# Final norm moved into the last MLP, output projection by token tile with the MLP's first norms inside it

## The chip, the cores and the metric

The kernel runs on the 8 cores of one Trainium2 chip, one sequence of the batch per core, with no traffic between cores. The time is the device time of the slowest core in microseconds (us). A core has five engines that run their own instruction streams and meet at semaphores: PE (TensorE, matmuls), DVE (VectorE), ACT (ScalarE), POOL (GpSimd) and SP (SyncE). Here POOL and SP mostly issue DMA transfers: POOL the weights (queue q0 in the profile), SP the activations, scratch tensors and the output (queue q1). Mutual order between engines exists only where one waits for another's semaphore.

## The reference, cut to what matters

```python
for l in range(2):                                   # D_MODEL = 1024, SEQ = 2048, D_FF = 4096
    sh1, sc1, g1, sh2, sc2, g2 = split(silu(c) @ ada_w[l] + ada_b[l])
    h = rmsnorm(x, norm1_g[l]) * (1 + sc1) + sh1
    ...                                              # four mixers, gates
    merged = einsum(gates, proj)                     # (2048, 1024)
    x = x + g1 * (merged @ w_out[l])                 # output projection
    h2 = rmsnorm(x, norm2_g[l]) * (1 + sc2) + sh2    # the MLP's norm
    x = x + g2 * (square(relu(h2 @ w_ff1[l])) @ w_ff2[l])
return rmsnorm(x, final_g)                           # final norm
```

rmsnorm(x, g) is x / sqrt(mean(x*x) + eps) * g over the 1024 channels of a token.

## The kernel before, in words

Per core the residual x lies in SBUF as `xT`: channels on the 128 partitions, 8 chunks of 128 channels, 2048 tokens along the free dimension, in float32. Tokens are worked on in 4 tiles (tt) of 512. Each engine's program is written out by hand, in order; `wait_ge(flag, event)` waits until that event of another engine has happened. Most weights have two or three buffers, and their loads wait until PE has used the buffer.

**Gates and branch projections** (`pe_merge`, `pe_tile`). 128 tiles t (32 pairs of channel chunk and branch, 4 token tiles each), with side pieces between them. In layer 0, 40 of the side pieces are "mod": products of the conditioning vector with the adaLN weights (PE L805), for which POOL loads four 256 KB blocks per piece (`adaw`, L1953), each piece's load waiting until PE has done the piece before. The last two, numbers 38 and 39, are used at tiles 122 and 124. In `pool_program` they are issued after the loop over t, and the weights of the output projection after them (`wout`, L2040).

**Output projection** (end of `pe_merge`, L884; `dve_merge`, L1843). For each of 8 output chunks `do`, and within it for each of 4 token tiles, PE adds up 8 matmuls of 128x128 by 128x512 in a PSUM bank, and DVE adds gate times the result to the old x, which SP has brought back from DRAM (`xin`, L2282, one channel chunk of 2048 tokens, 1 MB, two buffers). `wob` has two buffers of one chunk of W_out, 256 KB. All engines then meet at `join(..., ("merge", l))`.

**The MLP's first norms** (`pe_rms`, `act_rms_*`, `dve_rms`). Token tiles 0 and 1 are normalised after that join. For one tile: ACT squares x (one instruction over 128x4096, L960), PE sums over channels by 8 matmuls with a matrix of ones (L541), ACT takes logarithm and exponential (L967, L969) so that each partition has the inverse root, DVE scales chunk by chunk (L1386), ACT adds the shift and writes bf16 `h2` (L975). Tiles 2 and 3 are normalised inside the MLP.

**MLP.** Four passes p (two halves of the tokens by two halves of D_FF). In each, 32 groups g of 8 matmuls (L917, PSUM banks 2 to 4; ACT L1339 squares, DVE L1895 applies the relu and writes bf16 `f1`), then 16 groups o of 16 matmuls (L930, banks 5 and 6), whose results DVE adds into `xT` (L1909). o counts channel chunk first and token tile inside it. In layer 0, work for layer 1 is dealt out among these groups on ACT, DVE, PE, POOL and SP. `w2b` has three buffers. Another join follows.

**Final norm.** For each token tile: square (ACT L1361), sum (PE L943, 8 matmuls of 128x512), logarithm and exponential (L1365, L1367), 8 DVE products of 128x512 into `yn` (L1923), 32 transposes of 128x128 float32 on PE (L953) into PSUM, copies to `otok` by ACT (L1373) and DVE (L1930), and 4 stores of 512 KB by SP (L2298). `otok` has two buffers.

Of the kernel before, what the change touches and what calls it, by code (L numbers as in the profile page):

```python
# [87 lines left out]
def weights_in(nc):  # L88
# [3 lines left out]
    pm_d = dram_in("pm", [128, 20 * 128])  # L92
    Wd = []
# [22 lines left out]
    return x_d, cb_d, pm_d, Wd  # L116
# [6 lines left out]
def plan_sbuf(A):  # L123
# [201 lines left out]
    B.xin = [words(ut_top + 1024, L), B.a2]  # L325
    A.top = ut_top + 3072
    B.wob = [A.bf16(8 * 128).rearrange("p (k n) -> p k n", k=8) for _ in range(2)]
# [13 lines left out]
    A.top = top  # L341
    B.osq = A.bf16(8 * 512).rearrange("p (c t) -> p c t", c=8)
    B.ort = A.f32(512)
    B.yn = A.f32(8 * 512).rearrange("p (c t) -> p c t", c=8)
    B.otok = [A.f32(D), A.f32(D)]
# [3 lines left out]
def emit_program(table):  # L349
    nc = bass.Bass("TRN2", target_bir_lowering=False)  # L350
    x_d, cb_d, pm_d, Wd = weights_in(nc)
# [12 lines left out]
    with ExitStack() as st:  # L364
# [122 lines left out]

        o_pe = flag("o_pe")
        o_act = flag("o_act")
        o_dve = flag("o_dve")  # L490
        o_out = [flag(f"o_out{i}", 16) for i in range(2)]
# [43 lines left out]

        def pe_rms(P, l, which, tt, R):
# [23 lines left out]
        def pe_prep(P, l, q, s):  # L560
# [3 lines left out]
            for i in range(2 * (s - 3), 2 * (s - 2)) if 3 <= s <= 6 else []:  # L564
# [3 lines left out]
                elif q > 0:  # L568
                    P.wait_ge(a_k, l, q - 1) if i == 0 else P.wait_ge(a_bt, l, q - 1, 7)
                elif l > 0:  # L570
                    P.wait_ge(joined["dve"], ("merge", 0))
# [211 lines left out]

        def gate_bank(t):
# [81 lines left out]
        def pe_merge(P, l):  # L866
# [4 lines left out]
            for do in range(8):  # L871
                P.wait_ge(wo_in[do % 2], l, do)
                for tt in range(4):
                    i = do * 4 + tt
                    if i >= 4:
                        P.wait_ge(m_x, l, i - 4)
                    elif i >= 2:
                        P.wait_ge(m_sig, l, 123 + i)
# [3 lines left out]
                    for kc in range(8):  # L882
                        P.wait_ge(m_mrg, l, kc, tt)
                        mm = pe.matmul(banks[(4, 5, 2, 0)[i % 4]], lhsT=B.wob[do % 2][:, kc, :], rhs=B.mrg[kc][:, tt * 512:(tt + 1) * 512], start=kc == 0, stop=kc == 7)  # L884
                    mm.then_inc(m_mm.sem, m_mm.mark(l, "out", i))

        def pe_program(pe):
# [9 lines left out]
            for l in range(DEPTH):  # L897
# [5 lines left out]
                join(P, "pe", ("merge", l))  # L903
                pe_rms(P, l, 1, 0, B.f_rms)
                pe_rms(P, l, 1, 1, B.f_rms)
                for p in range(4):
                    hf = p // 2
                    for fc in range(16):
                        fi = p * 4 + fc // 4
                        P.wait_ge(w1_in[fi % 2], l, fi)  # L910
                        for t2 in range(2):
                            g = (p * 16 + fc) * 2 + t2
                            P.wait_ge(h_ok, l, 1, hf * 2 + t2)
                            if g >= 3:
                                P.wait_ge(f_dve, l, "f1", g - 3)
                            for kc in range(8):
# [4 lines left out]
                    for do in range(8):  # L921
                        di = p * 8 + do
                        P.wait_ge(w2_in[di % 3], l, di)
                        for t2 in range(2):
                            o = di * 2 + t2
                            if o >= 2:
                                P.wait_ge(f_dve, l, "x", o - 2)
                            for fc in range(16):
                                P.wait_ge(f_dve, l, "f1", (p * 16 + fc) * 2 + t2)
                                mm = pe.matmul(banks[5 + o % 2], lhsT=B.w2b[di % 3][:, fc, :], rhs=B.f1[:, fc, t2 * 512:(t2 + 1) * 512], start=fc == 0, stop=fc == 15)  # L930
                            mm.then_inc(f_mm.sem, f_mm.mark(l, "x", o))
                            if o == 17:
                                pe_rms(P, l, 1, 2, B.f_rms)
                            if o == 22:
                                pe_rms(P, l, 1, 3, B.f_rms)
                            if l + 1 < DEPTH and o % 16 == 0:
                                pe_prep(P, l + 1, p, 7)
                join(P, "pe", ("mlp", l))

            for tt in range(4):  # L940
                P.wait_ge(o_act, "sq", tt)
                for c in range(8):
                    mm = pe.matmul(banks[0], lhsT=B.onesb, rhs=B.osq[:, c, :], start=c == 0, stop=c == 7)  # L943
                mm.then_inc(o_pe.sem, o_pe.mark("sum", tt))
                P.wait_ge(o_dve, "yn", tt)
                for n4 in range(4):
                    n = tt * 4 + n4
                    for cg in range(2):
                        bank = banks[2 + (n * 2 + cg) % 4]
                        if n >= 2:  # L950
                            P.wait_ge(o_act if cg == 0 else o_dve, "ot", n - 2)
                        for c4 in range(4):
                            tr = pe.transpose(out=bank[:, c4 * 128:(c4 + 1) * 128], in_=B.yn[:, cg * 4 + c4, n4 * 128:(n4 + 1) * 128], identity=B.ident)  # L953
                        tr.then_inc(o_pe.sem, o_pe.mark("tr", n, cg))
# [16 lines left out]
        def act_rms_h(P, l, which, tt, R, hT, col):  # L971
            off = 24 if which == 1 else 0
            for c in range(8):
# [333 lines left out]
        def act_program(act):  # L1307
# [11 lines left out]
            for l in range(DEPTH):  # L1319
# [5 lines left out]
                join(P, "act", ("merge", l))  # L1325
                act_rms_sq(P, l, 1, 0, B.f_rms)
                act_rms_rt(P, l, 1, 0, B.f_rms)
                act_rms_sq(P, l, 1, 1, B.f_rms)
# [1091 lines left out]
```

## Time and profile before

| | us |
|---|---|
| runs shown | 3141.96, 3181.74, 2934.88 (median 3141.96) |
| profiled execution, its own time | 2939.01 |
| span of its slowest core (core 4) | 2937.1 |
| span of its fastest core (core 2) | 2906.3 |
| PE busy, core 4 | 2510.1 (85%) |
| DVE busy, core 4 | 1591.3 (54%) |
| ACT busy, core 4 | 1211.3 (41%) |

The span runs from a core's first instruction to its last. The shares are averages over stages; in which stage which engine is the limit has to be read from the stage itself. All rows below are of core 4.

### The profile page before, as it was taken

The numbers are of one execution on the slowest core, as the hardware profiler recorded it, in microseconds if no ns is written. First come the engines' busy times: TensorE is split into PE (matmuls) and PEld (weight loads), VectorE is DVE, ScalarE is ACT, GpSimd is POOL, SyncE is SP. The second block draws the span as 40 slices with busy tenths as digits, with TensorE's granted clock in tenths as the row PEclk, the third lists the DMA queues.
The fourth block names the chain that finished last, engine by engine and source line by source line (L and its number), as shares of the span: only waits on it lengthen the run. The fifth ranks groups of instructions, "written<-read, shape, count | busy, mean of one in ns | idle before, by whom it ended". The sixth has DMA issues, their size and how long they took to land.

```text
span 2937.1 us, 36195 instructions; the slowest of 8 cores (2906.3 to 2937.1 us)
## 1 busy us (share of the span) xinstructions
PE 2510.1 (85%) x11853; PEld 1140.6 (39%) x11853; DVE 1591.3 (54%) x2064; ACT 1211.3 (41%) x1674; POOL 337.7 (11%) x551
## 2 busy tenths in 40 slices
PE   4458878999989969989995888898989979999983
PEld 2223453333333424434442444343434424444442
DVE  5377667577744446656553465757765432333323
ACT  4666553666611042343226455466662040421203
POOL 1152010222223000000000001000000000000000
PEclk8678879999999979999997889999999989999986
DMA  9555562445455435554747744232223434334422
GB/s 256 178 140 136 151 165 60 125 115 138 119 172 162 138 62 102 103 100 70 134 98 177 165 132 103 58 68 35 61 41 83 120 57 87 58 72 70 81 44 107
DMA packets 173478, 318.84 MB, mean 109 GB/s; under 512 B 43816, under 2 KB 95856, under 8 KB 167152
## 3 DMA queue, kind: packets, MB, share of 16 engines
q0 software_dynamic: 62720, 159.68, 28.7%
q1 hardware_dynamic: 108272, 152.65, 17.4%
q10 hardware_dynamic: 2304, 4.20, 0.4%
q8 instruction: 101, 1.65, 0.2%
q14 instruction: 81, 0.66, 0.1%
HBM read 359.08 MB, written 70.35 MB: 146 GB/s over the span
## 4 chain that ended last, share of the span: by engine, by line
PE 67%; DVE 11%; ACT 8%; DMA 7%; issue 6%; SPq 0%; DVEq 0%; POOL 0%; ACTq 0%; POOLq 0%
PE ps L917 15%; PE ps L930 14%; PE ps L835 12%; PE ps L851 5%; PE ps L819 4%; PE ps L884 3%; DMA arena<-x 2%; PE ps L805 2%; PE ps L680 2%; DVE arena L1386 2%; PE ps L684 2%; ACT arena L975 1%; DVE arena L1679 1%; DMA arena<-adaw 1%; PE ps L594 1%
## 5 line engine op out<-in xcount | busy, mean ns | idle before, releaser
L835 PE MATMUL ps<-arena 128*128 128x512 bf16 x2048 | 494.9, 385 | 4.4 <-DMA arena<-wbr 4.4
L917 PE MATMUL ps<-arena 128*128 128x512 bf16 x2048 | 457.9, 385 | 26.9 <-ACT arena L975 16.9
L930 PE MATMUL ps<-arena 128*128 128x512 bf16 x2048 | 450.7, 381 | 14.4 <-DVE arena L1909 14.4
L1339 ACT ACTIVATE arena<-ps 128x512 f32<-128x512 f32 x256 | 152.7, 598 | 421.5 <-PE ps L917 381.9
L1206 ACT ACTIVATE arena<-ps,arena 128x512 f32<-128x512 f32 x256 | 175.0, 688 | 340.2 <-PE ps L835 338.1
L917 PEld LDWEIGHTS ps<-arena 128*128 128x128 bf16 x2048 | 200.9, 98 | 278.8 <-issue 46.4
L835 PEld LDWEIGHTS ps<-arena 128*128 128x128 bf16 x2048 | 198.7, 98 | 268.8 <-issue 42.0
L930 PEld LDWEIGHTS ps<-arena 128*128 128x128 bf16 x2048 | 199.6, 98 | 260.8 <-issue 23.6
L1895 DVE SCALAR_TENSOR_TENSOR arena<-ps,arena 128x512 bf16<-128x512 f32 x256 | 176.7, 691 | 208.7 <-ACT arena L1339 201.1
L851 PE MATMUL ps<-arena 128*128 128x512 bf16 x1024 | 265.1, 381 | 0.0
L1708 DVE SCALAR_TENSOR_TENSOR arena<-arena,ps 128x512 f32<-128x512 f32 x192 | 131.6, 685 | 243.8 <-PE ps L851 206.4
L1909 DVE SCALAR_TENSOR_TENSOR arena<-ps,arena 128x512 f32<-128x512 f32 x128 | 96.0, 752 | 270.0 <-PE ps L930 269.8
L851 PEld LDWEIGHTS ps<-arena 128*128 128x128 bf16 x1024 | 99.0, 98 | 132.2 <-issue 16.3
L1386 DVE SCALAR_TENSOR_TENSOR arena<-arena 128x512 f32<-128x512 f32 x128 | 90.7, 750 | 103.5 <-ACT arena L969 55.3
L819 PE MATMUL ps<-arena 128*128 128x512 bf16 x512 | 120.9, 378 | 2.1 <-DVE arena L1732 1.2
L884 PE MATMUL ps<-arena 128*128 128x512 bf16 x512 | 111.5, 378 | 3.4 <-DMA arena<-wout 2.3
L1953 POOL DMA_DIRECT2D arena<-adaw x160 | 85.9, 552 | 218.1 <-PE ps L805 182.3
L1942 POOL DMA_DIRECT2D arena<-wgate x64 | 34.7, 543 | 660.0 <-PE ps L851 660.0
L1704 DVE SCALAR_TENSOR_TENSOR arena<-arena,ps 128x512 f32<-128x512 f32 x64 | 44.4, 694 | 116.8 <-PE ps L851 95.6
L960 ACT ACTIVATE arena<-arena 128x4096 bf16<-128x4096 f32 x16 | 57.9, 3618 | 119.2 <-SPq L495 61.3
L1253 ACT ACTIVATE arena<-ps,arena 128x512 f32<-128x512 f32 x128 | 86.3, 686 | 49.8 <-DVE arena L1804 37.6
L594 PE MATMUL ps<-arena 128*128 128x512 bf16 x256 | 70.0, 439 | 36.4 <-ACT arena L982 25.6
(223 smaller groups left out, 3321.3 us busy)
## 6 DMA issues: line engine op xcount, KB each, us to landing
arena<-adaw POOLq DMA_DIRECT2D x160, 256.0 KB, 4.3
arena<-wff POOLq DMA_DIRECT2D x32, 1024.0 KB, 10.7
arena<-wff POOLq DMA_DIRECT2D x64, 512.0 KB, 7.3
xscr<-arena SPq DMA_DIRECT2D x8, 2048.0 KB, 17.2
arena<-angscr SPq DMA_DIRECT2D x128, 128.0 KB, 5.2
arena<-wgate POOLq DMA_DIRECT2D x64, 256.0 KB, 3.9
arena<-xscr SPq DMA_DIRECT2D x16, 1024.0 KB, 6.7
arena<-win POOLq DMA_DIRECT2D x8, 1024.0 KB, 18.3
```

The costliest lines, as they stand in the source:

```text
L594: mm = P.e.matmul(banks[2 + i % 3], lhsT=B.wss[l][:, kc, j * 128:(j + 1) * 128], rhs=B.hT[:, kc, tt * 512:(tt + 1) * 512], start=kc == 0, ...
L819: mm = pe.matmul(bank, lhsT=B.wlr[part][:, kc, :], rhs=B.hT[:, kc, tt * 512:(tt + 1) * 512], start=kc == 0, stop=kc == 7)
L835: mm = pe.matmul(gate_bank(t), lhsT=B.wgb[w % 2][:, kc, :], rhs=B.hT[:, kc, tt * 512:(tt + 1) * 512], start=kc == 0, stop=kc == 7)
L851: mm = pe.matmul(proj_bank(t), lhsT=B.wbb[w % 2][:, kc, :], rhs=rhs[:, tt * 512:(tt + 1) * 512], start=kc == 0, stop=kc == 3)
L884: mm = pe.matmul(banks[(4, 5, 2, 0)[i % 4]], lhsT=B.wob[do % 2][:, kc, :], rhs=B.mrg[kc][:, tt * 512:(tt + 1) * 512], start=kc == 0, stop= ...
L917: mm = pe.matmul(banks[2 + g % 3], lhsT=B.w1b[fi % 2][:, kc, fc % 4 * 128:(fc % 4 + 1) * 128], rhs=B.h2[:, kc, t2 * 512:(t2 + 1) * 512], s ...
L930: mm = pe.matmul(banks[5 + o % 2], lhsT=B.w2b[di % 3][:, fc, :], rhs=B.f1[:, fc, t2 * 512:(t2 + 1) * 512], start=fc == 0, stop=fc == 15)
L1206: P.e.activation(out=B.sgt[t % 3], in_=gate_bank(t), func=AF.Tanh, bias=B.pcol[l][:, R_BG + k * 8 + dch:R_BG + k * 8 + dch + 1], scale=0.5 ...
L1339: act.activation(out=B.fsq[g % 2], in_=banks[2 + g % 3], func=AF.Square).then_inc(f_act.sem, f_act.mark(l, g))
L1386: dve.scalar_tensor_tensor(out=R.tmp[c % 2], in0=B.xT[:, c, sl], scalar=B.modA[l][:, a:a + 1], in1=R.rt[tt % len(R.rt)], op0=ALU.mult, op1 ...
L1708: dve.scalar_tensor_tensor(out=B.mtmp[b], in0=B.sgt[t % 3], scalar=1.0, in1=proj_bank(t), op0=ALU.add, op1=ALU.mult).then_inc(m_prod.sem, ...
L1895: dve.scalar_tensor_tensor(out=B.f1[:, fc, t2 * 512:(t2 + 1) * 512], in0=banks[2 + g % 3], scalar=0.0, in1=B.fsq[g % 2], op0=ALU.is_gt, op ...
```

## The change

**Output projection by token tile.** The loops are exchanged: for each token tile all 8 output chunks. All 8 chunks of W_out now have their own buffer (8 `wob`, in memory that is free by then), so they are all loaded ahead; `xin` is now 4 channel chunks of one token tile (1 MB, in pieces of 2 KB where there were pieces of 8 KB). The four PSUM banks are 4, 5, 7 and 3 in place of 4, 5, 2 and 0.

**First norms inside it.** Once all chunks of token tile 0 are there, ACT squares it, PE does the 8 sum matmuls after output group 11, and DVE and ACT take the eight chunks one by one between DVE's additions 13 to 20; the same for tile 1 after group 19 and additions 21 to 28. The join behind the output projection is gone; PE, SP and POOL wait for its last additions where they need them (`m_x` 31).

**Final norm inside the last MLP.** `last_pieces` and the `pe_last_*`, `act_last_*`, `dve_last` functions deal it out. The sum over channels is now made by 32 matmuls with one column each, which give the mean square per token on the partitions; PE transposes x itself, and one DVE instruction (`dve_last`) multiplies the transposed x by the inverse root (per partition) and by final_g, which POOL loads as a 128x1024 tensor, and writes `otok` (four buffers now). There are 32 pieces of 4 transposes. Pieces 0 to 15 lie in pass 2 behind groups 32 to 47; in pass 3, o now counts token tile first, and pieces 16 to 27 lie behind groups 57 to 62. The last eight products of DVE and the transposes of four pieces are left for after the last group. For the token-first order all 8 blocks of w_ff2 of pass 3 are held at once, five of them in new buffers.

```diff
-            for do in range(8):
-                P.wait_ge(wo_in[do % 2], l, do)
-                for tt in range(4):
-                    i = do * 4 + tt
+            for tt in range(4):
+                for do in range(8):
+                    i = tt * 8 + do
+                    P.wait_ge(wo_in[do // 6], l, 5 if do < 6 else 7)
                     if i >= 4:
                         P.wait_ge(m_x, l, i - 4)
...
                     mm.then_inc(m_mm.sem, m_mm.mark(l, "out", i))
+                    if tt in (1, 2) and do == 3:
+                        P.wait_ge(m_sig, l, 126)
+                        pe_rms(P, l, 1, tt - 1, B.m_rms)
...
-                join(P, "act", ("merge", l))
-                act_rms_sq(P, l, 1, 0, B.f_rms)
...
+                P.wait_ge(m_x, l, 7)
+                P.wait_ge(mod_add, l, "h")
+                act_rms_sq(P, l, 1, 0, B.m_rms)
+                act_rms_rt(P, l, 1, 0, B.m_rms)
+                act_rms_h(P, l, 1, 0, B.m_rms, B.h2, half, range(3))
+                P.wait_ge(m_x, l, 15)
+                act_rms_sq(P, l, 1, 1, B.m_rms)
+                act_rms_h(P, l, 1, 0, B.m_rms, B.h2, half, range(3, 8))
+                act_rms_rt(P, l, 1, 1, B.m_rms)
+                act_rms_h(P, l, 1, 1, B.m_rms, B.h2, half)
...
+                    if 13 <= i < 21 or 21 <= i < 29:
+                        dve_rms_part(P, l, 1, (i - 13) // 8, B.m_rms, (i - 13) % 8)
...
-                if l == 0:
-                    for i in range(MOD_TILES.index(120) + 1, 40):
-                        late_mod_weights(P, i)
...
+                    if l == 0 and do == 6:
+                        for i in range(MOD_TILES.index(120) + 1, 40):
+                            late_mod_weights(P, i)
+                        P.wait_ge(z_mm, 0, side_no[0]["mod", 0, 0, 39])
+                    pool.dma_start(out=B.wob[do], in_=W["wout"][do].rearrange("p (k n) -> p k n", k=8)).then_inc(wo_in[do // 6].sem, wo_in[do // 6].mark(l, do))
...
+                    sp.dma_start(out=B.xin[k % 2], in_=xs_d.rearrange("c p t -> p c t")[:, k % 2 * 4:k % 2 * 4 + 4, k // 2 * 512:(k // 2 + 1) * 512]).then_inc(x_re[k % 2].sem, x_re[k % 2].mark(l, k))
...
+        def last_pieces(o):
+            return {57: (16, 17), 58: (18, 19), 59: (20, 21), 60: (22, 23), 61: (24, 25), 62: (26, 27)}.get(o, (o - 32,) if 32 <= o < 48 else ())
+
+        def pe_last_sum(P, tt):
...
+            for n4 in range(4):
+                n = tt * 4 + n4
+                for c in range(8):
+                    mm = P.e.matmul(banks[0][:, n:n + 1], lhsT=B.osq[:, c, n4 * 128:(n4 + 1) * 128], rhs=B.onesb[:, 0:1], start=c == 0, stop=c == 7)
...
+        def dve_last(P, i):
+
+            n, cg = (i // 2, i % 2) if i < 24 else (12 + i % 4, i // 28)
+            P.wait_ge(gn_in, "final")
+            P.wait_ge(o_act, "rt", n // 4)
+            P.wait_ge(o_pe, "tr", i)
+            if n >= 4:
+                P.wait_ge(o_out[n % 4], n - 4)
+            sl = slice(cg * 512, (cg + 1) * 512)
+            P.e.scalar_tensor_tensor(out=B.otok[n % 4][:, sl], in0=last_bank(i), scalar=B.ort[:, n:n + 1], in1=B.fgb[:, sl], op0=ALU.mult, op1=ALU.mult).then_inc(o_tok.sem, o_tok.mark(i))
...
+            pe_last_tr(P, 28)
+            P.wait_ge(f_dve, DEPTH - 1, "x", 62)
+            pe_last_tr(P, 29)
+            pe_last_sum(P, 3)
+            P.wait_ge(f_dve, DEPTH - 1, "x", 63)
+            pe_last_tr(P, 30)
+            pe_last_tr(P, 31)
```

**POOL at the end of layer 0's gate tiles.** The names are the tensors loaded; in brackets is the semaphore that a row waits for first (`m_mm` and `z_mm` are signals of PE, `u_dve` one of DVE). Before:

```order
L1942 DMA arena<-wgate0 128x1024 [waits m_mm]
L1943 DMA arena<-wbr0 128x512
L1953 DMA arena<-adaw1 128x512 [waits z_mm]
L1953 DMA arena<-adaw1 128x512 x3
L1953 DMA arena<-adaw1 128x512 [waits z_mm]
L1953 DMA arena<-adaw1 128x512 x3
L2040 DMA arena<-wout0 128x1024 [waits u_dve]
L2040 DMA arena<-wout0 128x1024
```

With the change:

```order
L2028 DMA arena<-wgate0 128x1024 [waits m_mm]
L2029 DMA arena<-wbr0 128x512
L2126 DMA arena<-wout0 128x1024 [waits u_dve]
L2126 DMA arena<-wout0 128x1024 x5
L2039 DMA arena<-adaw1 128x512 [waits z_mm]
L2039 DMA arena<-adaw1 128x512 x3
L2039 DMA arena<-adaw1 128x512 [waits z_mm]
L2039 DMA arena<-adaw1 128x512 x3
L2126 DMA arena<-wout0 128x1024 [waits z_mm]
L2126 DMA arena<-wout0 128x1024
```

Six loads of W_out stand ahead of the adaLN weights of mod pieces 38 and 39 where they stood behind them; the last two stand behind PE's mod piece 39.

**PE at the end of the last MLP** (`f_dve` and `o_tok` are signals of DVE, `o_act` of ACT; 128x512 is a product of bf16 data, 128x128 a transpose of float32). Before, the last group and the start of the final norm:

```order
L930 MATMUL ps6<-arena 128x512 [waits f_dve]
L930 MATMUL ps6<-arena 128x512 x15
L943 MATMUL ps0<-arena 128x512 [waits join_act,join_dve,join_pool,join_sp,o_act]
L943 MATMUL ps0<-arena 128x512 x7
L953 MATMUL ps2<-arena 128x128 [waits o_dve]
L953 MATMUL ps2<-arena 128x128 x3
```

With the change, from the last group to the end of PE's program:

```order
L1024 MATMUL ps6<-arena 128x512 [waits f_dve]
L1024 MATMUL ps6<-arena 128x512 x15
L589 MATMUL ps2<-arena 128x128 [waits o_tok]
L589 MATMUL ps2<-arena 128x128
L589 MATMUL ps2<-arena 128x128 [waits f_dve] x2
L589 MATMUL ps5<-arena 128x128 x4
L578 MATMUL ps0<-arena 128x1 [waits o_act]
L578 MATMUL ps0<-arena 128x1 x31
L589 MATMUL ps6<-arena 128x128 x4
L589 MATMUL ps3<-arena 128x128 [waits o_tok]
L589 MATMUL ps3<-arena 128x128 x3
```

Of four rounds of square, sum, root, product and transpose behind the last group, one sum and 16 transposes are left; the other 112 transposes and 96 one-column matmuls stand between the groups ahead of it.

## Rows read from the trace of the kernel before

**Rows 1.** The page: span, and busy time of PE, DVE and ACT with their shares.

```profile
span 2937.1 us, 36195 instructions; the slowest of 8 cores (2906.3 to 2937.1 us)
PE 2510.1 (85%) x11853; PEld 1140.6 (39%) x11853; DVE 1591.3 (54%) x2064; ACT 1211.3 (41%) x1674; POOL 337.7 (11%) x551
```

**Rows 2.** Table by stages, layer 1: us, busy time and count by engine, clock, DMA.

```profile
core 4: us, PE busy (x) PEld busy (x) DVE busy (x) ACT busy (x) POOL busy (x), PEclk, DMA share, GB/s
2298.35:2357.50 59.15, 55.78 (x257) 24.56 (x255) 25.45 (x34) 0.15 (x2) 3.18 (x6) 1.00 0.47 134
2357.50:2386.43 28.93, 9.93 (x25) 3.00 (x26) 11.43 (x16) 22.08 (x24) 1.06 (x2) 0.68 0.37 74
2386.43:2442.64 56.21, 56.21 (x249) 24.76 (x250) 21.45 (x31) 18.27 (x31) 2.65 (x5) 0.95 0.35 66
2442.64:2497.89 55.25, 55.25 (x257) 24.85 (x256) 11.97 (x16) 0.60 (x1) 3.71 (x7) 1.00 0.48 86
2622.00:2842.70 220.70, 220.67 (x1023) 99.01 (x1021) 68.20 (x96) 38.27 (x64) 11.65 (x22) 1.00 0.37 67
2842.70:2937.10 94.40, 36.88 (x160) 26.08 (x160) 33.40 (x49) 29.01 (x28) 0.00 (x0) 0.64 0.22 89
```

**Rows 3.** The same table for layer 0, from the output projection's start.

```profile
978.80:1036.80 58.00, 55.71 (x257) 24.61 (x255) 25.44 (x34) 0.17 (x1) 3.17 (x6) 1.00 0.46 136
1036.80:1065.25 28.45, 9.86 (x25) 3.05 (x25) 11.33 (x16) 22.01 (x24) 2.99 (x5) 0.73 0.55 92
1065.25:1078.40 13.15, 13.15 (x48) 5.16 (x48) 4.71 (x11) 3.47 (x7) 0.00 (x0) 0.80 0.00 1
```

**Rows 4.** Timeline of the first norm, layer 1: start, us, instruction, idle and its releaser.

```profile
2357.50 3.62 ACT L960 ACTIVATE arena<-arena 128x4096 bf16<-128x4096 f32 x1 [59.00 <-SPq L495]
2364.70 1.28 ACT L967 ACT_TABLE_LOAD   x1 [3.57 <-PE ps L541]
```

**Rows 5.** Groups of the whole run: line, shapes, busy us and mean ns, idle before.

```profile
L1386 DVE SCALAR_TENSOR_TENSOR arena<-arena 128x512 f32<-128x512 f32 x128 | 90.7, 750 | 103.5 <-ACT arena L969 55.3 <-ACT arena L975 47.7 <-issue 0.3
```

**Rows 6.** Timeline of the final norm: the last addition, one round, the last copies.

```profile
2842.85 0.75 DVE L1909 SCALAR_TENSOR_TENSOR arena<-ps,arena 128x512 f32<-128x512 f32 x1 [2.70 <-PE ps L930]
2843.85 3.62 ACT L1361 ACTIVATE arena<-arena 128x4096 bf16<-128x4096 f32 x1 [55.68 <-DVEq L495]
2858.34 5.75 PE L953 MATMUL ps<-arena 128*128 128x128 f32 x32 [7.15 <-DVE arena L1923]
2933.39 0.69 DVE L1930 COPY arena<-ps 128x512 f32<-128x512 f32 x1 [0.54 <-DMA out<-arena]
```

**Rows 7.** PE in three stretches: 24 16-column matmuls, L953's start, 8 float32 matmuls (12 columns).

```profile
1139.05:1139.87 0.82, 0.82 (x26) 1.00 0.00 0
2858.34:2860.20 1.86, 1.86 (x9) 0.50 0.00 0
972.76:973.65 0.89, 0.89 (x9) 1.00 0.00 0
```

**Rows 8.** Timeline, layer 0: the last two loads for mod pieces, then W_out, then old x.

```profile
951.89 2.15 POOL L1953 DMA_DIRECT2D arena<-adaw  x4 [2.16 <-PE ps L805]
956.54 2.61 PE L805 MATMUL ps<-arena 128*32 128x512 f32 x8
959.71 2.13 POOL L1953 DMA_DIRECT2D arena<-adaw  x4 [5.66 <-PE ps L805]
961.82 0.56 POOL L2040 DMA_DIRECT2D arena<-wout  x1
```

**Rows 9.** DMA issues of the run: tensor, queue, count, KB each, median us to landing.

```profile
arena<-adaw POOLq DMA_DIRECT2D x160, 256.0 KB, 4.3
arena<-xscr SPq DMA_DIRECT2D x16, 1024.0 KB, 6.7
arena<-win POOLq DMA_DIRECT2D x8, 1024.0 KB, 18.3
out<-arena SPq DMA_DIRECT2D x16, 512.0 KB, 2.7
```

More of the change, by code:

```diff
@@ L92, in weights_in @@
     pm_d = dram_in("pm", [128, 20 * 128])
+    fg_d = dram_in("fg", [128, D])
     Wd = []
@@ new lines, in pe_last_tr @@
+        def pe_last_tr(P, i):
+            n, cg = (i // 2, i % 2) if i < 24 else (12 + i % 4, i // 28)
+            if last_before(i) is not None:
+                P.wait_ge(o_tok, last_before(i))
+            for c4 in range(4):
+                c = cg * 4 + c4
+                P.wait_ge(f_dve, DEPTH - 1, "x", x_final(n // 4, c))
+                tr = P.e.transpose(out=last_bank(i)[:, c4 * 128:(c4 + 1) * 128], in_=B.xT[:, c, n * 128:(n + 1) * 128], identity=B.ident)
+            tr.then_inc(o_pe.sem, o_pe.mark("tr", i))
@@ L920, in pe_program @@
                                 pe_prep(P, l + 1, p, (g % 32 - 25) // 2 + 3)
[L921 to L954, printed above, removed]
+                            if l + 1 == DEPTH and g in (72, 82):
+                                pe_last_sum(P, (g - 72) // 10)
@@ new lines, in pe_program @@
+                    for i in range(16):
+                        do, t2 = out_at(l, p, i)
+                        o, di = p * 16 + i, p * 8 + do
+                        if is_last(l, p) and do >= 3:
+                            P.wait_ge(w2_spare[do // 5], 0, 1 if do < 5 else 2)
+                        else:
+                            P.wait_ge(w2_in[di % 3], l, di)
+                        w2 = B.w2z[do] if is_last(l, p) else B.w2b[di % 3]
+                        if o >= 2:
+                            P.wait_ge(f_dve, l, "x", o - 2)
+                        for fc in range(16):
+                            P.wait_ge(f_dve, l, "f1", (p * 16 + fc) * 2 + t2)
+                            mm = pe.matmul(banks[5 + o % 2], lhsT=w2[:, fc, :], rhs=B.f1[:, fc, t2 * 512:(t2 + 1) * 512], start=fc == 0, stop=fc == 15)
+                        mm.then_inc(f_mm.sem, f_mm.mark(l, "x", o))
+                        if o == 17:
+                            pe_rms(P, l, 1, 2, B.f_rms)
+                        if o == 22:
+                            pe_rms(P, l, 1, 3, B.f_rms)
+                        if l + 1 < DEPTH and i == 0:
+                            pe_prep(P, l + 1, p, 7)
+                        if l + 1 == DEPTH:
+                            if o == 56:
+                                pe_last_sum(P, 2)
+                            for piece in last_pieces(o):
+                                pe_last_tr(P, piece)
@@ L969, in act_rms_rt, with act_rms_h @@
             P.e.activation(out=rt, in_=rt, func=AF.Exp, scale=-0.5).then_inc(r_rt.sem, r_rt.mark(l, which, tt))
-        def act_rms_h(P, l, which, tt, R, hT, col):
+        def act_rms_h(P, l, which, tt, R, hT, col, chunks=range(8)):
             off = 24 if which == 1 else 0
-            for c in range(8):
+            for c in chunks:
                 P.wait_ge(r_xn, l, which, tt, c)
@@ L1915, in dve_program @@
                                 dve_prep(P, l + 1, p, 7)
[L1916 to L1930 removed]
+                        if l + 1 == DEPTH and o < 61:
+                            for piece in last_pieces(o):
+                                dve_last(P, piece)
+                if l + 1 < DEPTH:
+                    join(P, "dve", ("mlp", l))
+            for piece in range(24, 32):
+                dve_last(P, piece)
         def lru_weights(P, l, j, part):
```

215 lines of the change are left out of this document (120 added, 95 removed).

## The prediction, made before the changed kernel was timed

> **What bounds the kernel now.** I read the page first: PE is busy 85% of the span, DVE 54%, ACT 41% [rows 1], so PE is the engine to follow, and the question is where it is not at full work. The table by stages answers it for layer 1 [rows 2]. In the MLP and in the output projection PE is busy throughout at a granted clock of 1.00, which is its level of 2.4 GHz: 256 matmuls take 55.25 us, 0.216 us each. Three stretches differ. Between the projection and the MLP lie 28.93 us with 9.93 us of slow PE work. The first half pass after it takes 56.21 us for its last 248 matmuls, since the clock still starts low (mean 0.95). And behind the last MLP group come 94.40 us of final norm, in which PE, DVE, ACT and the stores take turns. Layer 0 has the same gap, 28.45 us, and a slow start, 13.15 us for 48 matmuls at a mean clock of 0.80 [rows 3]. The timeline shows why the gaps exist: ACT's first square starts 59.00 us after its last work, when the join lets it [rows 4], and the final norm's square likewise after 55.68 us, 1.0 us behind DVE's last addition [rows 6].
>
> **The first norms and the projection, layer 1.** From the projection's start to the end of the first half pass the kernel takes 59.15 + 28.93 + 56.21 = 144.29 us [rows 2]. With the change PE runs 256 projection matmuls (55.25), 16 sum matmuls of the same shape (16 x 0.216 = 3.45) and the 256 matmuls of the half pass (55.25), together 113.95. **Gain 30.3 us.** It needs the norm's work to fit beside the groups, one every 1.73 us. DVE adds a norm product (0.75 us [rows 5]) to each addition (0.75 us [rows 6]) in groups 13 to 28, 1.6 us with the steps between, just below 1.73. ACT's squares of 3.62 us [rows 4] start after additions 7 and 15. Counted from the projection's start: sum 0 is done near 22.5 us and the root near 26; DVE wants it at 27. The second root comes near 44 where DVE wants it at 42.5, a delay that four PSUM banks cover (PE is three groups ahead, 5.2 us). The last norm product falls near 56, and PE needs tile 1 at 60.4. The margin is about 4 us. I also count the two short pauses of PE inside the projection (59.15 against 55.25) as gone, because all W_out chunks are loaded ahead.
>
> **Layer 0, the same.** 58.00 + 28.45 + 13.15 = 99.60 us [rows 3] against 55.25 + 3.45 + 56 x 0.216 (8 matmuls of the first group and 48) = 70.8. Gain 28.8 us. Against it stands POOL's new order. Mod piece 38's weights were issued at 951.89 and used at 956.54 [rows 8], so PE took them almost as they landed. Now six W_out loads stand between. They cost 6 x 0.54 = 3.2 us of issuing (four loads take 2.15 [rows 8]) and put 1.5 MB into the same queue. Four loads of 256 KB issued over 2.15 us land 4.3 us after each issue [rows 9], 1 MB in some 6.5 us; the six started before piece 38's, so part of the 1.5 MB is through by then. I take **4 us** of delay for PE at tile 122; piece 39 keeps its distance, since its load waits for piece 38 as before. The lower end is 0 (all of it in parallel), the upper 12 us (3.2 of issue and 1.5 MB at that rate, 9.3, with nothing overlapped). **Net 24.8 us.** The last two W_out loads wait for mod piece 39, and are wanted six groups into the projection, 10.4 us later plus four tiles of gates: covered.
>
> **Old x in pieces of 2 KB.** A 1 MB load landed in 6.7 us [rows 9] and is wanted about 8 us after its issue, as before. Its pieces now have the size of adaw's (4.3 us for 256 KB); the nearest bad row is win, 1 MB in pieces of 1 KB, 18.3 us. With PE three groups ahead, a buffer pair sustains about 10.5 us per load before PE stops. I take nothing; the far end is 18.3, which costs (18.3 + 3) - 13.8 = 7.5 us on three of the buffer turns, 22 us a layer. Below nothing it cannot go: the projection already counts at full rate.
>
> **What is moved into the last MLP.** The transposes of 28 of the 32 pieces, 28 x 4 = 112, and 3 x 32 = 96 one-column matmuls now stand between PE's groups, and there PE has no idle time: every us counts. The trace shows float32 transposes only at clock 0.50, 9 in 1.86 us [rows 7], 0.21 each; the nearest at clock 1.00 are 8 float32 matmuls with 128 weights and 12 columns in 0.89 us, 0.11 each. Half the clock and twice the time agree, so I take 0.11: 12.3 us, upper end 23.5. For the narrow sums 24 matmuls of 16 columns in 0.82 us, 0.034 each [rows 7]: 3.3 us, upper end 0.11 each, 10.6. Together **15.6 us lost**. DVE's and ACT's parts lie in passes where they are busy 12 to 22 and 1 to 18 us of 55 [rows 2]: covered.
>
> The Trainium skill's page "TensorE: Matmul & The Clock Gate", part 4, says that transposes do not count as work for the clock, which speaks against moving them between groups; by it they would pull the clock down there, a rival below. The rows do not test that: the transposes at clock 0.50 came after an idle of 7.15 us [rows 6].
>
> **The tail.** Counted from the last group's end (94.40 us now): DVE's addition ends after 0.9 (2842.70 to 2843.60) [rows 6], ACT squares a quarter (0.9) by 2.2, PE's 32 narrow matmuls end by 3.6, logarithm and exponential of 4 columns by 4.6, then eight DVE products of 0.75 with steps, 6.3 us, by 10.9. The stores of 512 KB go out after products 5 to 8; the last lands 2.7 us [rows 9] after its issue if alone, 1 to 2 us later behind three others. **15 us**, between 13 and 22 (four stores one behind the other, 4 x 2.7 from 9 us on, make 20). Gain 94.4 - 15 = 79.4, net of the 15.6 above **63.8 us**.
>
> **Sum.** 30.3 + 24.8 + 63.8 = 118.9 us. Against the profiled execution's own 2939.01 us (span 2937.1) that gives **2820 us**, 4.0% less. The lowest of the runs shown, 2934.88, is within 0.2% of that execution; the median shown, 3141.96, is 6.9% above it. My time and range stand on the profiled execution's footing; a median like the one shown would be higher by that 6.9%.
>
> **Rivals.**
> **A, as summed** (chance 0.70): 2820, own range 2800 to 2850 (0 of adaw delay and a tail of 13 on one side; transposes and sums at their upper ends, +18, and adaw at 12, +8, on the other).
> **B, new waits take part of the place** (0.16). The loads of old x land late in both layers and PE waits for them: 44 us at the far end, with adaw's 8 more 2872; half of it is likelier, 2842, and with adaw 2850. For it: row win; against it: the 2 KB pieces of adaw.
> **C, the clock at the transposes** (0.06). If four transposes behind a group drop the clock to 1.2 GHz, pass 2's second half (55.25 us) and groups 57 to 62 (6 x 3.45) take twice as long: +76, 2896. Against it: four transposes are 0.5 us between groups of 3.45 us of dense matmuls.
> **D, the norm does not hide** (0.04), so the edit does not do what it says. The margins above are 4 us; if DVE's and ACT's mutual waits (it waits for ACT 103.0 us over 128 products before [rows 5]) stretch the chain, the gap comes back. Both gaps back in full cost 55: 2875.
> **E, slower** (0.04). The pauses were what let the clock stay at 2.4 GHz. The longest stretch without a pause that the rows show is 220.7 us; the change makes one of 530 us in layer 1 (544.4 - 30.3 + 15.6). If the clock falls to 1.2 GHz after 221 us of it, 309 us of work take twice as long: 3129. It decides from 178 us of work at the low level on (119 to lose the gain, 59 for 2%). Against it: the clock is 1.00 to that stretch's end. The same page of the Trainium skill, in the part on the clock gate, tells of a limiter that holds a die at 13/16 once three of its cores run dense matmuls; by it two layers' some 1000 us of dense work would take 230 us more, about 3050. Eight cores do that already in these rows, at 1.00.
>
> **Numbers.** 2% is about what a measurement of this kernel can tell from no change; it lies at 2880. A, B and most of D fall below it: faster 0.89. C, and the ends of B and D: same 0.07. E: slower 0.04. The range goes from 2800 to 2866: A almost whole (0.68) and three quarters of B (0.12).
>
> **What would show it.** In the changed trace: no square of 128x4096 behind an idle ACT in either layer; the first MLP matmul within 1 us of the last projection matmul, at clock 1.00; 59 us for the projection with its sums; a mod piece waiting some 4 us for adaw near tile 122; four transposes in 0.4 to 0.5 us between groups; from the last group to the end 15 us. Wrong would be: DVE's addition in the projection waiting for the load of old x (B), the clock below 1.00 from pass 2 on (C, E), PE waiting for ACT's last chunk at the MLP's second group (D), or a tail above 22 us.

## The result, and the profile after

The changed kernel took 3040.64, 2816.19, 3159.11 and 2821.8 us, median 2931.22; the kernel before, timed beside it, 3141.96, 3181.74, 2934.88 and 2942.26, median 3042.11. In the two longer runs of the changed kernel the cores of one die worked at a lower granted clock than those of the other (in the run of 3159.11 us 0.805 against 0.942), and the kernel before spreads as far, so the ratio is taken from the two shorter runs of each: **0.9593, 95% interval 0.9527 to 0.9659**, 4.1% faster. The forecast was 2820 us and a ratio of 0.96. The profiled execution took 2816.19 us; the mean span of its eight cores is 2808.6 us against 2920.9 before, **112.3 us less**. I use that mean below wherever kernels are compared, as it hangs less on one core. It is not exact either: between executions of one kernel it moved by 8 us (2773.8 to 2781.9 for the kernel of the last experiment) and 11 us (2871.1 to 2882.4 for the one with the old final norm), and most kernels below have one execution with a trace. Where a difference is of that size, the stages inside the trace carry the argument.

The page of the changed kernel answers to [rows 1]: span, then busy time of each engine.

```profile
span 2814.5 us, 36267 instructions; the slowest of 8 cores (2802.2 to 2814.5 us)
PE 2476.0 (88%) x11949; PEld 1129.2 (40%) x11949; DVE 1578.1 (56%) x2048; ACT 1202.1 (43%) x1670; POOL 338.6 (12%) x552
```

The table by stages answers to [rows 2, 3]: from, to, length, busy time and count by engine, granted clock, DMA share, GB/s. The first two lines are layer 0 (projection, then the first MLP matmuls), the rest layer 1 to the end.

```profile
990.32:1049.06 58.74, 58.74 (x274) 26.41 (x272) 34.98 (x49) 22.44 (x24) 0.90 (x2) 1.00 0.52 144
1049.06:1061.31 12.25, 12.25 (x57) 5.34 (x55) 5.33 (x11) 3.74 (x7) 1.91 (x3) 1.00 0.15 43
2272.00:2330.74 58.74, 58.74 (x274) 26.42 (x272) 34.98 (x49) 22.43 (x24) 0.91 (x2) 1.00 0.50 144
2330.74:2386.15 55.41, 55.41 (x258) 24.94 (x257) 22.21 (x32) 18.57 (x31) 3.19 (x6) 1.00 0.40 76
2496.60:2564.50 67.90, 61.48 (x274) 26.84 (x272) 22.94 (x32) 21.19 (x23) 3.71 (x7) 0.95 0.40 70
2564.50:2800.03 235.53, 235.53 (x1233) 114.63 (x1231) 84.14 (x120) 54.42 (x85) 11.66 (x22) 1.00 0.44 90
2800.03:2814.50 14.47, 3.76 (x49) 2.71 (x47) 6.11 (x9) 1.53 (x3) 0.00 (x0) 0.67 0.37 147
```

In both layers the projection with its 16 sum matmuls takes 58.74 us with PE busy in every one of them, and the MLP's first matmul follows at once, at clock 1.00. The two gaps of [rows 2, 3] are gone. From the last MLP group to the end there are 14.47 us where there were 94.40. One stretch is left in the MLP where PE is not full: 2496.60 to 2564.50, 67.90 us for 58.7 us of work.

### The profile page after: what moved, and what is told of

Its sections match the earlier page's. It is cut to its first block, busy times and chain, and to the rows that moved or that the text cites. A ratio compares the mean times of both kernels' runs of the same rounds, so it can differ in the third digit from the quotient of the medians.

```text
span 2814.5 us, 36267 instructions; the slowest of 8 cores (2802.2 to 2814.5 us)
## 1 busy us (share of the span) xinstructions
PE 2476.0 (88%) x11949; PEld 1129.2 (40%) x11949; DVE 1578.1 (56%) x2048; ACT 1202.1 (43%) x1670; POOL 338.6 (12%) x552
## 4 chain that ended last, share of the span: by engine, by line
PE 70%; DVE 10%; ACT 6%; DMA 6%; issue 5%; SPq 2%; POOL 0%; DVEq 0%; ACTq 0%; POOLq 0%
PE ps L1006 16%; PE ps L1024 14%; PE ps L920 13%; PE ps L936 6%; PE ps L969 4%; PE ps L904 4%; PE ps L890 2%; DMA arena<-x 2%; PE ps L762 2%; PE ps L766 2%; DMA arena<-adaw 2%; DVE arena L1773 1%; DVE arena L1480 1%; PE ps L676 1%; ACT arena L1067 1%
## 5 line engine op out<-in xcount | busy, mean ns | idle before, releaser
L920 PE MATMUL ps<-arena 128*128 128x512 bf16 x2048 | 493.4, 384 | 0.0
L1024 PE MATMUL ps<-arena 128*128 128x512 bf16 x2048 | 455.3, 382 | 14.7 <-DVE arena L2003 14.7
L1006 PE MATMUL ps<-arena 128*128 128x512 bf16 x2048 | 450.1, 381 | 10.3 <-DVE arena L1988 8.8
L936 PE MATMUL ps<-arena 128*128 128x512 bf16 x1024 | 265.4, 381 | 0.0
L936 PEld LDWEIGHTS ps<-arena 128*128 128x128 bf16 x1024 | 99.0, 98 | 131.8 <-issue 15.6
L904 PE MATMUL ps<-arena 128*128 128x512 bf16 x512 | 120.9, 378 | 1.2 <-issue 0.3
L969 PE MATMUL ps<-arena 128*128 128x512 bf16 x512 | 111.5, 378 | 0.0
L1067 ACT ACTIVATE arena<-arena 128x512 bf16<-128x512 f32 x128 | 89.1, 720 | 48.5 <-DVE arena L1480 48.2
L890 PE MATMUL ps<-arena 128*32 128x512 f32 x320 | 84.3, 620 | 24.3 <-DMA arena<-adaw 17.9
```

The lines of the kernel that those rows point to most:

```text
L890: mm = pe.matmul(bank[g * 32:g * 32 + 32, :], lhsT=B.condz2[:, half * 4 + g, 11 - row:43 - row], rhs=B.adq[g], start=True, stop=True)
L904: mm = pe.matmul(bank, lhsT=B.wlr[part][:, kc, :], rhs=B.hT[:, kc, tt * 512:(tt + 1) * 512], start=kc == 0, stop=kc == 7)
L920: mm = pe.matmul(gate_bank(t), lhsT=B.wgb[w % 2][:, kc, :], rhs=B.hT[:, kc, tt * 512:(tt + 1) * 512], start=kc == 0, stop=kc == 7)
L936: mm = pe.matmul(proj_bank(t), lhsT=B.wbb[w % 2][:, kc, :], rhs=rhs[:, tt * 512:(tt + 1) * 512], start=kc == 0, stop=kc == 3)
L969: mm = pe.matmul(out_bank(i), lhsT=B.wob[do][:, kc, :], rhs=B.mrg[kc][:, tt * 512:(tt + 1) * 512], start=kc == 0, stop=kc == 7)
L1006: mm = pe.matmul(banks[2 + g % 3], lhsT=B.w1b[fi % 2][:, kc, fc % 4 * 128:(fc % 4 + 1) * 128], rhs=B.h2[:, kc, t2 * 512:(t2 + 1) * 512], s ...
```

## Experiments

**The wait at gate tile 122.** The timeline of the changed kernel at layer 0's last mod pieces answers to [rows 8]: start, length, instruction, and in brackets the idle time before it with what ended it.

```profile
950.32 3.20 POOL L2126 DMA_DIRECT2D arena<-wout  x6
953.44 2.23 POOL L2039 DMA_DIRECT2D arena<-adaw  x4
966.19 3.87 PE L890 MATMUL ps<-arena 128*32 128x512 f32 x8 [8.34 <-DMA arena<-adaw]
969.99 2.82 PE L920 MATMUL ps<-arena 128*128 128x512 bf16 x8
```

PE stands still for 8.34 us until the weights have landed, and then runs the mod piece in 3.87 us instead of about 2.4 and the next gate product in 2.82 instead of 1.90, as the clock is at 0.50 after the stop. The table by stages has the clock of the mod piece (the third number from the end):

```profile
966.19:970.00 3.81, 3.81 (x9) 0.71 (x9) 0.00 (x0) 0.00 (x0) 0.00 (x0) 0.50 0.15 59
```

On the eight cores the wait is 5.2 to 9.0 us, mean 6.6. The first experiment puts the order back:

```diff
+                if l == 0:
+                    for i in range(MOD_TILES.index(120) + 1, 40):
+                        late_mod_weights(P, i)
                 for do in range(8):
                     if l == 0 and do == 6:
-                        for i in range(MOD_TILES.index(120) + 1, 40):
-                            late_mod_weights(P, i)
                         P.wait_ge(z_mm, 0, side_no[0]["mod", 0, 0, 39])
```

> The changed kernel with one thing put back: POOL issues the adaLN weights of mod pieces 38 and 39 ahead of the first six loads of W_out, as before the change. Theory 1 (the six W_out loads, in front on the same queue, are what keeps PE at gate tile 122): the wait of PE's mod piece 38, 8.3 us in the changed kernel, falls below 1 us, the two matmul groups behind it run at the full clock again, the output projection starts 9 to 11 us earlier, and the span falls from about 2814 to about 2804 us. The W_out loads are then issued some 9 us later, near the end of the gate tiles, and PE's first projection group waits less than 1 us for them. Rival (the wait comes from the queue being full of other loads at that place, whatever the order): piece 38 or 39 still waits 5 us or more, and the span stays within 3 us.

Its timeline, the same places (the first PE line is piece 38, the next two piece 39):

```profile
954.55 2.25 PE L890 MATMUL ps<-arena 128*32 128x512 f32 x8
962.02 1.05 PE L890 MATMUL ps<-arena 128*32 128x512 f32 x2
964.35 1.02 PE L890 MATMUL ps<-arena 128*32 128x512 f32 x2 [1.28 <-DMA arena<-adaw]
978.52 20.88 PE L969 MATMUL ps<-arena 128*128 128x512 bf16 x94
```

Piece 38 has no wait, piece 39 one of 1.28 and one of 0.26 us, and the projection (L969) starts at 978.52 instead of 990.32. That is 11.8 us, of which 3.2 were there before tile 122, so the order is worth 8.6 us on this core. The mean span falls from 2808.6 to 2799.2 us, **9.3 us**, and the mean wait of 6.6 us with the 2.4 us lost to the slow clock makes 9.0. So the order was the cause, and its whole price is about 9 us, where I had taken 4.

Why it cost more was the question of another run:

```diff
...
+                if l == 0:
+                    for do in range(6):
+                        pool.dma_start(out=B.wob[do].rearrange("p k n -> p (k n)").bitcast(F32), in_=W["wout"][do][:, 0:512]).then_inc(plain.sem, plain.mark(do))
+                    for i in range(MOD_TILES.index(120) + 1, 40):
+                        late_mod_weights(P, i)
+                    P.wait_ge(plain, 5)
                 for do in range(8):
                     if l == 0 and do == 6:
-                        for i in range(MOD_TILES.index(120) + 1, 40):
-                            late_mod_weights(P, i)
```

> Settles why six W_out loads of 256 KB cost PE about 10 us at gate tile 122 where 4 were forecast. The kernel that issues the adaLN weights of mod pieces 38 and 39 ahead of W_out, and at the place where the changed kernel has its six W_out loads, six extra loads of the same 256 KB each, with float32 on both sides; W_out itself is loaded afterwards. (The real W_out loads read 512 KB of float32 each and write 256 KB of bf16.) Theory (a load that converts costs by what it reads, twice what it writes): the extra loads take half as long, mod piece 38 waits 2 to 5 us where it waited 8.3. Rival (the cost is by bytes written or by the number of issues, six times 0.54 us and the queue's latency): mod piece 38 waits 7 us or more, as in the changed kernel.

The table by stages of the changed kernel just ahead of PE's wait and in it (two lines), then of this run while PE waits (one line) and PE's timeline there:

```profile
953.40:957.90 4.50, 4.46 (x21) 1.82 (x19) 1.98 (x3) 1.38 (x2) 2.27 (x5) 1.00 0.98 132
957.90:962.00 4.10, 0.00 (x0) 0.00 (x0) 1.38 (x2) 0.00 (x0) 0.00 (x0) 0.96 1.14 165
```

```profile
958.00:964.00 6.00, 0.69 (x4) 0.10 (x1) 1.79 (x3) 0.67 (x1) 0.00 (x0) 0.77 0.95 322
964.33 3.86 PE L891 MATMUL ps<-arena 128*32 128x512 f32 x8 [5.64 <-DMA arena<-adaw]
```

With the converting W_out loads in the queue the DMA engines are fully busy (0.98 and 1.14) and move 132 and 165 GB/s; with loads of the same bytes written and no conversion they are as busy (0.95) and move 322. But piece 38 still waits: 2.3 to 6.6 us on the eight cores, mean 4.0, against 6.6. The answer lies between the two theories: 2.6 of the 6.6 us go with the converting loads, the other 4.0 are six loads ahead in the queue, without any conversion. A W_out load reads 512 KB and writes 256, so twice 165 is 330 GB/s read, near the 322; whether the reading or the converting costs the time, the run does not separate. The mean span of this run, 2807.0 us, is only 1.6 us below the changed kernel's. My 4 us would have been right for loads without conversion, on the wait alone. The slow clock behind the wait comes on top.

**The two halves apart.** One kernel has the new projection and the old final norm, the other the reverse. Their edits are the two halves of the diff; the first in a line or two:

```diff
-            return l == DEPTH - 1 and p == 3
+            return False
...
+                yn = dve.scalar_tensor_tensor(out=B.yn[:, c, :], in0=B.xT[:, c, full(tt)], scalar=fg, in1=B.ort, op0=ALU.mult, op1=ALU.mult)
```

> The changed projection and first norms, with the final norm as before the change (four rounds behind the last MLP group, with the join). Additive theory: this half of the change gives 30.3 us in layer 1 and 28.8 less some 10 of the adaLN wait in layer 0, 49 us, ratio to the kernel before 0.983, span about 2872 where the kernel before has 2921 as the mean over cores. Rival 1 (the two halves overlap in what they save, for instance through the clock): under 40 us here. Rival 2 (old x in pieces of 2 KB delays DVE): DVE's additions in the projection wait for the load. From the last group to the end 94 us as before.

Ratio 0.9835 (0.9761 to 0.9908), mean span 2875.7 us: **45.2 us** less than before, 49 expected. The interval reaches to both sides of 0.98, so this half alone is faster, but not surely by 2%.

The second:

```diff
-            for tt in range(4):
-                for do in range(8):
-                    i = tt * 8 + do
+            for do in range(8):
+                P.wait_ge(wo_in[do % 2], l, do)
+                for tt in range(4):
...
+                join(P, "act", ("merge", l))
```

> The other half: projection, its joins and the first norms as before the change, the final norm dealt out as in the changed kernel. Additive theory: 94.4 less 14.5 us of tail, less 28 x 4 transposes of 0.109 us and 96 narrow matmuls of 0.026 us inside the MLP (14.7 us), so 65 us less than the kernel before, ratio 0.978, mean over cores about 2856 us. Rival (the transposes between the groups cost the clock or a wait): less than 50 us here, with a granted clock under 1.00 in the third and fourth pass.

Cores 0 and 1 of its profiled execution had a mean clock of 0.923 and 0.927, the other six 0.934 to 0.936; those six take 2856.9 us on average against 2920.7 for the same cores before, **63.8 us** less, 65 expected. The lower clock of the two is a stretch in layer 0, ahead of what this run changes: from 880 to 1030 us cores 0 and 1 had 0.81, the other six 1.00. Over all eight cores the gain is 59.6 us. 45.2 + 63.8 = 109.0 (104.8 with all eight), against 112.3 for both together: the halves add up within the spread of the executions, and neither lives from the other. The rival, a clock under 1.00 at the transposes, did not show: from 2620 to 2780 us the clock is 1.00 on every core.

**The norm's place.** This run keeps the new loops, buffers and loads and has no join, but does the first norms behind the projection.

```diff
-                    if tt in (1, 2) and do == 3:
-                        P.wait_ge(m_sig, l, 126)
-                        pe_rms(P, l, 1, tt - 1, B.m_rms)
+            P.wait_ge(m_sig, l, 126)
+            pe_rms(P, l, 1, 0, B.m_rms)
+            pe_rms(P, l, 1, 1, B.m_rms)
...
-                P.wait_ge(m_x, l, 7)
+                P.wait_ge(m_x, l, 31)
...
-                    if 13 <= i < 21 or 21 <= i < 29:
-                        dve_rms_part(P, l, 1, (i - 13) // 8, B.m_rms, (i - 13) % 8)
+            dve_rms(P, l, 1, 0, B.m_rms)
+            dve_rms(P, l, 1, 1, B.m_rms)
```

> The changed kernel with the same loops, buffers and loads, without the join, but with the first norms' work of all engines behind the projection instead of inside it. Theory (the gap was the norm's own chain on ACT, PE and DVE, not the join and not the loads): the gap comes back nearly whole, 25 to 29 us between the last projection matmul and the second MLP group in each layer, and a slow start of the clock, so 52 to 60 us more than the changed kernel, mean over the cores about 2864 us. Rival (the join and the loads of W_out and w_ff1 behind it were a good part of the gap): less than 20 us per layer.

Its table by stages: projection, gap, of layer 0 and then of layer 1.

```profile
983.42:1038.69 55.27, 55.25 (x257) 24.66 (x254) 24.69 (x33) 0.00 (x0) 0.75 (x2) 1.00 0.54 153
1038.69:1068.40 29.71, 10.05 (x24) 3.03 (x25) 12.07 (x17) 22.11 (x24) 1.91 (x3) 0.69 0.06 17
2322.18:2377.45 55.27, 55.25 (x256) 24.66 (x254) 24.43 (x33) 0.00 (x0) 0.73 (x2) 1.00 0.63 152
2377.45:2407.35 29.90, 10.42 (x25) 3.09 (x26) 12.08 (x17) 22.12 (x24) 0.54 (x1) 0.62 0.06 18
```

The gaps are back, though DMA is nearly idle in them (share 0.06) and there is no join. To compare their lengths, both have to start at PE's last projection matmul. In [rows 2, 3] the projection's stretch ends 1.1 us later, at ACT's square. PE's timeline before, layer 1 (two lines) and layer 0:

```profile
2313.46 7.07 PE L884 MATMUL ps<-arena 128*128 128x512 bf16 x32 [1.13 <-DVE arena L1843]
2321.65 34.73 PE L884 MATMUL ps<-arena 128*128 128x512 bf16 x160 [1.13 <-DMA arena<-wout]
1014.81 20.88 PE L884 MATMUL ps<-arena 128*128 128x512 bf16 x96 [1.18 <-DMA arena<-wout]
```

The last matmuls end at 1035.69 and 2356.38, so the gaps before were 29.56 and 30.05 us, against 29.71 and 29.90 here. The length is the same without the join and nearly without loads: the gap was the norm's own chain over ACT, PE and DVE. On the six cores that kept the clock, the span is 2861.0 us, 51.8 us more than the changed kernel's 2809.2 on the same six (60.3 over all eight; cores 6 and 7 had 0.81 from 2120 to 2170 us, ahead of layer 1's projection, where the other six had 0.97). The projection alone takes 55.27 us now; from its start to its last matmul it took 56.89 and 58.03 before. So the new loops and loads give 1.6 and 2.8 us a layer. The waits for W_out that they remove are 1.2 and 1.1 us of it; the other pause in layer 1 was one for DVE.

**Transposes, twice.** Every transpose between the groups of the last MLP is issued two times.

```diff
-            for c4 in range(4):
+            for c4 in [k for k in range(4) for _ in range(2 if i < 28 else 1)]:
```

> The changed kernel with each of the 112 transposes that stand between the groups of the last MLP issued twice (the second writes the same bank again). Theory (PE is the limit there, and a transpose costs 0.109 us and nothing else): four more add 0.44 us at each place, the third and fourth pass get 12.2 us longer, the mean over the cores goes from 2808.6 to about 2821 us, and the granted clock in both passes stays 1.00. Rival (transposes don't count as work for the clock, so enough of them between groups pull it down): a clock under 1.00 behind the groups with 16 transposes in a row (57 to 62), and more than 20 us of extra time.

The chain of waits in the third pass (start, length, what), of the changed kernel and then of this run:

```profile
2625.30 3.45 PE ps L1024 x16
2629.19 3.45 PE ps L1024 x16
```

```profile
2635.17 3.45 PE ps L1024 x16
2639.49 3.45 PE ps L1024 x16
2643.82 3.45 PE ps L1024 x16
```

A group and its transposes take 3.89 us in the one and 4.33 in the other; four transposes cost 0.44 us, 0.109 each, the doubled ones the same. The table by stages of this run over the third pass's groups and over the last pass's:

```profile
2635.17:2704.39 69.22, 69.22 (x385) 39.32 (x384) 24.00 (x32) 0.60 (x1) 3.71 (x7) 1.00 0.60 122
2759.65:2826.30 66.65, 66.65 (x387) 36.52 (x385) 17.98 (x24) 8.48 (x10) 0.53 (x1) 1.00 0.16 47
```

The clock is 1.00 in both, even with 16 transposes in a row. On six cores the span is 2818.8 us, 10.6 more than the changed kernel's 2808.3 on them; 12.2 were expected. Left out are cores 4 and 5 (over all eight it is 14.8), and since this run asks about the clock, it matters where theirs was lower. The same table for 870 to 950 us, core 4 and then core 6:

```profile
870.00:950.00 80.00, 80.00 (x319) 27.91 (x316) 32.87 (x49) 13.79 (x20) 25.90 (x49) 0.81 0.55 156
870.00:950.00 80.00, 76.67 (x314) 27.20 (x320) 35.02 (x52) 13.79 (x20) 29.95 (x56) 1.00 0.63 164
```

That is in layer 0, some 1700 us ahead of the first doubled transpose, and from 2600 to 2700 us, among the transposes, all eight cores have 1.00. So the doubling is not the cause; what is, no run here shows.

**One more norm dealt out.** The stretch left in the second pass (67.90 us above) has the norms of token tiles 2 and 3 in two blocks of eight products on DVE. This run deals them out as the change did with tiles 0 and 1, and has the first experiment's order of loads.

```diff
-                        if o == 18:
-                            dve_rms(P, l, 1, 2, B.f_rms)
-                        if o == 23:
-                            dve_rms(P, l, 1, 3, B.f_rms)
...
+                        if 18 <= o < 22 or 24 <= o < 28:
+                            for c in (2 * (o % 6), 2 * (o % 6) + 1):
+                                dve_rms_part(P, l, 1, 2 + o // 24, B.f_rms, c)
```

> The same as the run before, and also the norms of token tiles 2 and 3, which lie in the second pass of each layer's MLP, dealt out: DVE takes two of the eight norm products behind each of its additions 18 to 21 and 24 to 27 where it took all eight in one block, and ACT its additions of the shift likewise. In the changed kernel PE waits 4.4 and 2.0 us there in layer 1 and runs 48 matmuls in 12.94 instead of 10.36 us at a clock that fell, 9 us in all; layer 0 has the same place. Theory 1 (that wait is of the same kind as the one the change removed, a norm in one piece while PE has two banks): about 9 us less per layer, so 15 to 18 us on top of the run before, span about 2787. Rival (in layer 0 DVE is the limit there, since two parts of the next layer's preparation stand behind each addition): only layer 1 gains, 9 us, span about 2795. Against the kernel before: ratio 0.953 to 0.956.

The timeline of the changed kernel there, with PE's two waits for DVE:

```profile
2516.62 12.94 PE L1024 MATMUL ps<-arena 128*128 128x512 bf16 x48 [4.40 <-DVE arena L2003]
2540.22 21.96 PE L1024 MATMUL ps<-arena 128*128 128x512 bf16 x101 [2.02 <-DVE arena L2003]
```

The table by stages of the new kernel for the same pass, layer 0 and layer 1, and then from the start of layer 1's projection nearly to its last MLP group:

```profile
1221.35:1280.90 59.55, 59.55 (x297) 27.21 (x296) 37.63 (x59) 32.14 (x34) 3.73 (x7) 1.00 0.63 123
2476.53:2535.27 58.74, 58.74 (x273) 26.41 (x272) 22.55 (x32) 21.34 (x23) 3.70 (x7) 1.00 0.46 81
2252.00:2770.00 518.00, 518.00 (x2542) 241.70 (x2540) 198.01 (x281) 135.66 (x195) 25.67 (x49) 1.00 0.44 91
```

58.74 us instead of 67.84 (from 2496.66, the pass's first matmul, to 2564.50) in layer 1, 59.55 instead of 72.23 (1231.77 to 1304.00) in layer 0. Mean span 2776.4 us, 22.8 less than the first experiment; ratio to the kernel before **0.9485 (0.9414 to 0.9557)**. Layer 0 gained 12.7 us and layer 1 9.1, together 21.8, so the rival, DVE as the limit in layer 0, is wrong, and the 9 us expected of each layer were too few for layer 0. This kernel is the fastest of the study, and in it PE works 518 us without a pause at clock 1.00.

## Why the prediction was right in its sum and wrong in its range

**The sum.** Forecast 118.9 us; measured 122.8 between the two profiled executions (2939.01 and 2816.19) and 112.3 in the mean over the cores. The second is the fairer number: before, the slowest core lay 16 us above the mean of its execution, after only 6, so that 2816 came so close to 2820 is in part luck. The 9.3 of the adaLN order instead of 4 would explain 5.3 of the 6.6 us by which the mean is short; the spread of the mean is as large.

**The range missed, and this is the step that failed.** The measured median is 2931.22 us; the range ended at 2866. The prediction had said that its time and range stand on the profiled execution's footing and that the median shown was 6.9% above that, and then left those 6.9% out of the range. The measured median lies 4.1% above the profiled execution (2816.19). Nothing of that comes from the change: the kernel before has the same spread (2934.88 to 3181.74). Where in such a spread a median of four runs falls is chance. A range for it has to reach from the low end of the sum to the high end with that spread on top, here 2800 to 2866 x 1.069 = 3064.

**First norms and projection, layer 1: right.** Forecast 113.95 us from the projection's start to the end of the half pass; measured 58.74 + 55.41 = 114.15. The forecast times on DVE and ACT held to about one us: the second root was done 43.5 us after the projection's start where 44 were forecast. One reading was loose: of the 3.9 us counted as PE's two short pauses, the pauses are 2.3 and the end of the stretch behind the last matmul 1.1. The sum does not depend on it.

**Layer 0: right but for one term.** Forecast 70.8 us for projection and 56 matmuls, measured 58.74 + 12.25 = 70.99. The adaLN term, which comes ahead of that stretch, was the mis-sized one: 4 us forecast, 9.3 measured, inside its upper end of 12. What failed was the price of the six loads, taken from loads that don't convert [rows 9], and the clock behind the wait, which I did not count.

**Old x in pieces of 2 KB: right.** A median of 7.2 us to landing where it was 6.7, and on core 0 one wait of DVE of 3.0 us in the whole run, none of PE.

**Moved into the last MLP: right.** 112 transposes at 0.109 us and three sums at 0.80 us make 14.6 us; forecast 15.6. Each narrow matmul took 0.025 instead of 0.034 us. The Trainium skill's page "TensorE: Matmul & The Clock Gate", part 4, says that transposes do not count as work for the clock. The runs show no harm from it here: clock 1.00 with up to 16 in a row between groups.

**The tail: right.** Forecast 15 us, measured 14.47. The timeline shows the parts, after the last addition. The eight products took 5.36 us where 6.3 were forecast and ended at 9.6 instead of 10.9; the stores then took 4.9 us where 4.1 were left for them, so two small errors offset each other.

```profile
2801.22 1.06 ACT L598 ACTIVATE arena<-arena 128x1024 bf16<-128x1024 f32 x1 [7.66 <-DVE arena L2003]
2802.42 0.94 PE L578 MATMUL ps<-arena 128*128 128x1 bf16 x32 [0.41 <-ACT arena L598]
2804.26 5.36 DVE L616 SCALAR_TENSOR_TENSOR arena<-ps,arena 128x512 f32<-128x512 f32 x8 [3.14 <-ACT arena L605]
```

**The rivals.** B (loads of old x) did not happen. C (the clock at the transposes) is refuted by the doubled transposes. D (a norm that does not hide) did not happen; its price was right, as the run with the norms behind shows: 51.8 us where 55 were named. E (the clock falls without pauses) did not happen: in the changed kernel PE worked from 2564.50 to 2800.03 at 1.00, and in the last experiment's, which has no pause left in layer 1, 518 us at 1.00. The Trainium skill's page "TensorE: Matmul & The Clock Gate", part 1, has the limiter that the prediction named, 13/16 of the clock (0.81) for a whole die once three of its cores run dense matmuls. The traces agree in part. The level of 0.81 is there, in layer 0, for 80 and 150 us on two cores of a die while its other two kept 1.00 (the runs with doubled transposes and with the old projection). But in the last experiment the clock is 1.00 on all eight cores from 2270 to 2760 us, with PE busy 486 to 490 us of the 490, so it did not come with the longer stretch of work.

## What to carry to other kernels

A norm between two matmul stages can be read from a profile as a gap whose length is its chain over the engines. If the first stage is ordered so that whole token tiles are finished early, the norm fits beside it, one DVE product behind each DVE addition, and the same treatment paid again inside the MLP, where DVE did a norm in one block while PE had two banks to go on with. When a step moves past others in a queue, price the loads in front of it by what kind they are, and count the slow clock behind a wait that they cause.

## What the runs showed of the hardware that I had not expected

With loads that convert float32 to bf16 in the queue the DMA engines were fully busy (0.98 and 1.14) at 132 to 165 GB/s, where float32 loads of the same written size moved 322 (at 0.95). A wait of 8.34 us left PE at clock 0.50, and the mod piece and the gate product behind it took 1.5 and 0.9 us longer than at 1.00. A matmul with one column follows the next every 0.025 us (32 in 0.80). The granted clock has a third value besides 0.50 and 1.00: with PE busy throughout, cores 4 and 5 had 0.81 from 870 to 950 us of one execution, and the other six cores 1.00.
